# Four of the nine chunks of an input projection moved behind and into the attention, dense-attention branch first

### What does this kernel compute?

```python
def mixer_sublayer(x, pos, w_in, g_q, w_uq, g_kv, w_ukv, w_o_mla, w_o_dsa, w_out):
    c_q, c_kv, k_r, dq, dk, dv, iq, ik, iw, gates = split_cols(x @ w_in)
    y_a = mla_branch(c_q, c_kv, k_r, pos, g_q, w_uq, g_kv, w_ukv) @ w_o_mla
    y_b = dsa_branch(dq, dk, dv, iq, ik, iw, pos) @ w_o_dsa
    g = jax.nn.sigmoid(gates.astype(jnp.float32)).astype(x.dtype)
    merged = g[..., :D_MODEL] * y_a + g[..., D_MODEL:] * y_b
    return merged @ w_out
```

### What does the change do?

Of the nine chunks only the first five (ATT) stay ahead of uq and ukv. The sixth runs in four pieces between the turns of keys and queries. The last three, all gate columns, are cut into 24 pieces of two blocks (six matmuls each); two pieces go into each of the rounds 1 to 12 of the attention loop. PSUM banks are dealt out anew: scores in banks 4 and 5, turned probabilities in 6 and 7, attention outputs of both branches in 0 and 1 in turn, gate chunks in 2 and 3. The chunks are copied raw, and the sigmoids are taken in place after the attention. Turning the latents moves from step 11 of 18 to step 8 of 10, their rests to step 9. Selection rounds 1 to 7 and the selection itself move behind the key turns and into the first attention units. The query rope moves ahead of the ukv evacuation, and the buffer qm of the queries moves from that of xT to that of dT. The MLA heads are turned inside the attention's last rounds, and oa runs for both halves before ob.

```diff
 def mixer_units(l):
-    return ([("in", l, c, k) for c in range(NCH) for k in range(2)] + [("uq", l, 0), ("uq", l, 1), ("ukv", l)]
-            + [(w, l, h) for h in range(2) for w in ("oa", "ob")] + [("out", l, h, k) for k in range(2) for h in range(2)])
+    return ([("in", l, c, k) for c in range(ATT) for k in range(2)] + [("uq", l, 0), ("uq", l, 1), ("ukv", l)]
+            + [("in", l, c, k) for c in range(ATT, NCH) for k in range(2)] + [(w, l, h) for w in ("oa", "ob") for h in range(2)] + [("out", l, h, k) for k in range(2) for h in range(2)])
...
+        def proj_bank(c, t):
+
+            if c < ATT:
+                return bank[(T * c + t) % 4]
+            return bank[(6 if c == ATT else 2) + t]
...
# ScalarE
-                for m in range(2 * NCH):
+                for m in range(2 * ATT):
                     head(m + SPLIT)
                     if m % 2:
-                        chunk(m // 2)
+                        for t in range(T):
+                            chunk_tile(m // 2, t)
...
-                    if m == 11:
+                    if m == 8:
                         latents_turned()
...
+                head(15)
+                head(16)
+                queries_turned(0)
+                dsa_turned(0)
+                chunk_tile(ATT, 0)
+                queries_turned(1)
+                dsa_turned(1)
+                chunk_tile(ATT, 1)
...
+                heads_turned(0)
+                for h in range(2):
+                    sigmoids(h, 0)
+                heads_turned(1)
+                for h in range(2):
+                    sigmoids(h, 1)
...
# VectorE
-                for m in range(2 * NCH):
+                for m in range(2 * ATT):
                     rest(m + SPLIT)
...
                     if m == 7:
                         latents_normed()
-                    if m in (9, 10):
-                        ropes_dsa(m - 9)
-                    if m == 11:
+                        best_keys(range(0, 1))
+                    if m == 8:
+                        for t in range(T):
+                            ropes_dsa(t, True)
+                    if m == 9:
                         latents_rest()
-                    if 8 <= m < 16:
-                        best_keys(range(R * (m - 8) // 8, R * (m - 7) // 8))
-                    if m == 16:
-                        selection()
-                rest(18 + SPLIT)
+                for t in range(T):
+                    ropes_dsa(t, False)
+                rest(13)
+                dve.wait_ge(uq_ev, 4 * (l + 1))
+                for t in range(T):
+                    rope(heads_of(qm[:, t, :], HEADS)[:, :, NOPE:QK], t, HEADS, ROPE, rope32, (qm_roped, T * l + t + 1))
+                rest(14)
...
+                keys_turned(0)
+                rest(15)
+                keys_turned(1)
+                rest(16)
+                best_keys(range(1, 4))
...
                 for u in range(16):
                     maxima(u)
+                    if u == 0:
+                        rest(17)
+                    if u < 4:
+                        best_keys(range(4 + u, 5 + u))
                     if u == 4:
-                        rest(19 + SPLIT)
+                        rest(18)
+                    if u == 5:
+                        selection()
...
+                heads_rest(0)
+                norm_heads(1)
+                rest(23)
+                gate_mla(0)
+                heads_rest(1)
+                rest(24)
+                gate_mla(1)
...
# TensorE
+            def gate_piece(f):
+
+                chunk(ATT + 1 + f // 8, f // 4 % 2, f // 2 % 2, range(f % 2 * 2, f % 2 * 2 + 2))
...
-            for m in range(2 * NCH):
+            for m in range(2 * ATT):
...
-                if m == 11:
+                if m == 8:
                     latents_turn()
             pe.wait_ge(c_rest, T * (l + 1))
...
+            chunk(ATT, 0, 0)
+            keys_turn(0)
+            chunk(ATT, 0, 1)
+            keys_turn(1)
+            queries_turn(0)
+            dsa_turn(0, C_DQ, dq_roped)
+            chunk(ATT, 1, 0)
+            queries_turn(1)
+            dsa_turn(1, C_DK, dsa_roped)
+            chunk(ATT, 1, 1)
...
+            f = 0
             for i in range(16 + 3):
                 if i < 16:
                     qk(i)
+                if 1 <= i < 13:
+                    gate_piece(f)
+                    f += 1
                 if 2 <= i < 18:
                     turn_probs(i - 2)
+                if 1 <= i < 13:
+                    gate_piece(f)
+                    f += 1
                 if i >= 3:
                     pv(i - 3)
+                if i == 17:
+                    pe.wait_ge(proj_ev, base + T * NCH)
+                    heads_turn(0)
...
-            branch("oa", 0, 0)
-            branch("ob", 1, 0)
-            branch("oa", 0, 1)
-            turn_merged(0)
-            branch("ob", 1, 1)
+            pe.wait_ge(o_rest, 4 * l + 2)
+            branch_tile("oa", 0, 0, 0)
+            branch_tile("oa", 0, 0, 1).then_inc(ya_mm, 1)
+            heads_turn(1)
+            branch_tile("oa", 0, 1, 0)
+            branch_tile("oa", 0, 1, 1).then_inc(ya_mm, 1)
+            pe.wait_ge(o_rest, 4 * (l + 1))
+            for t in range(T):
+                branch_tile("ob", 1, 0, t).then_inc(y_mm, 1)
+            for t in range(T):
+                branch_tile("ob", 1, 1, t).then_inc(y_mm, 1)
+                turn_merged(0, t)
```

More of the change, by code:

```diff
@@ L65 @@
 assert STARTS[0] + W >= C_GA
+ATT = 1 + sum(c < C_GA for c in STARTS[1:])
+assert (ATT, NCH) == (5, 9)
 def chunks_to(col):
@@ L170, in build @@
         xT = put("xT", [P, 2, KD, SEQ], r_xT, F32R)
-        qm = put("qm", [P, T, HEADS * QK], r_xT)
         r_proj = region(T * D_IN * 4)
@@ L202, in build @@
         dT = put("dT", [P, 2, 4, SEQ], r_dT)
+        qm = put("qm", [P, T, HEADS * QK], r_dT + 2048)
         qTd, kTd = dT[:, 0], dT[:, 1]
@@ L263, in build @@
         sin_in, trig_done, tables = sem("sin_in_ready"), sem("trig_done"), sem("rope_tables_ready")
-        proj_mm, proj_ev = sem("proj_mm"), sem("proj_evacuated")
+        proj_mm, proj_ev, gates, dq_roped = sem("proj_mm"), sem("proj_evacuated"), sem("gates_ready"), sem("dsa_q_roped")
         idx_roped, dsa_roped, qm_roped = (sem(n) for n in ("idx_roped", "dsa_roped", "qm_roped"))
@@ L364, in slot_before, with gate @@
             return before_ if type(j) is int and before_ < EARLY[0] else before_ + len(EARLY)
+        def proj_bank(c, t):
+            if c < ATT:
+                return bank[(T * c + t) % 4]
+            return bank[(6 if c == ATT else 2) + t]
+        def gate(l, h, t, b):
+            return proj[:, t, (C_GB if b else C_GA) + h * W:(C_GB if b else C_GA) + (h + 1) * W], 8 * l + 4 * b + 2 * h + t + 1
         def halves(n, k, cols):
@@ L673, in head, with chunk_tile, sigmoids @@
                     make_head(act, first + m)
-                def chunk(c):
+                def chunk_tile(c, t):
                     c0, n = CHUNKS[c]
+                    act.wait_ge(proj_mm, T * (NCH * l + c) + t + 1)
+                    act.copy(proj[:, t, c0:c0 + n], proj_bank(c, t)[:, 0:n]).then_inc(proj_ev, 1)
+                def sigmoids(h, b):
                     for t in range(T):
[L678 to L688, removed]
+                        act.wait_ge(proj_ev, T * NCH * (l + 1))
+                        g, _ = gate(l, h, t, b)
+                        act.activation(g, g, ACT.Sigmoid).then_inc(gates, 1)
                 def squares():
@@ L747, in _, with queries_turned, dsa_turned @@
                         act.copy(qm[:, t, h * 384:(h + 1) * 384], bank[4 + 2 * t + h][:, 0:384]).then_inc(uq_ev, 1)
-                head(2 * NCH + 2 + SPLIT)
-                for i in range(2):
+                    head(13 + h)
+                def queries_turned(t):
+                    for h in range(2):
+                        act.wait_ge(mq_tr, 4 * l + 2 * t + h + 1)
+                        act.copy(qTm[:, 4 * h:4 * h + 4, t * P:(t + 1) * P],
+                                 bank[4 + h][0:QK, :].rearrange("p (k s) -> p k s", k=4)).then_inc(mq_ev, 1)
+                def dsa_turned(i):
                     for t in range(T):
@@ L773, in turned_probs @@
                         act.wait_ge(pv_mm, k - NPT + 1)
-                    act.copy(pT[:, u % NPT, :], bank[2 + u % 2][:, 0:384]).then_inc(p_ev, 1)
+                    act.copy(pT[:, u % NPT, :], bank[6 + u % 2][:, 0:384]).then_inc(p_ev, 1)
                 for i in range(16 + 1):
@@ L780, in _, with heads_turned @@
                         turned_probs(i - 1)
-                for m in range(2):
+                    if i == 0:
+                        head(17)
+                    if i == 2:
+                        head(18)
+                    if i in (3, 4):
+                        chunk_tile(6, i - 3)
+                    if i == 5:
+                        head(19)
+                    if i == 6:
+                        head(20)
```

(214 more changed lines are left out.)

2 lines of the change are left out of this document (removed).

### What does the profiler show before the change?

How to read it: one execution, slowest core, us unless ns; L and a number is a source line. 1 busy time by engine, 2 the same in 40 slices (tenths; PEclk the granted TensorE clock), 3 DMA queues, 4 the chain that set the end, 5 groups by cost and what they waited for, 6 DMA issues and landing times.

```text
span 1651.9 us, 20816 instructions
## 1 busy us (share of the span) xinstructions
PE 1599.5 (97%) x7633; PEld 1331.0 (81%) x7634; DVE 1291.6 (78%) x1293; ACT 1017.7 (62%) x931; POOL 58.2 (4%) x55
## 2 busy tenths in 40 slices
PE   7999999999999998999999999999999999999996
PEld 6887788888788777888888888888888888888885
DVE  6786665445687656888888888888888898888887
ACT  5557334343455623776776777776776776776773
POOL 0000000000000000100100100100100100100000
PEclk9999999999999997999999999999999999999998
DMA  9552356555446146699999999999999998999991
GB/s 331 177 179 76 103 192 215 182 188 191 157 147 204 52 154 246 232 369 327 370 377 327 375 371 326 375 370 326 374 369 329 365 379 325 369 379 321 378 373 59
DMA packets 230074, 452.59 MB, mean 274 GB/s; under 512 B 9856, under 2 KB 15488, under 8 KB 230016
## 3 DMA queue, kind: packets, MB, share of 16 engines
q1 hardware_dynamic: 226064, 447.57, 76.0%
q10 hardware_dynamic: 3952, 4.26, 0.9%
HBM read 450.75 MB, written 1.05 MB: 274 GB/s over the span
## 4 chain that ended last, share of the span: by engine, by line
PE 94%; DVE 3%; ACT 1%; DMA 1%; issue 0%; DVEq 0%; SPq 0%; ACTq 0%
PE bank L1284 28%; PE bank L1286 28%; PE bank L1285 28%; PE bank L1654 4%; PE bank L1599 2%; PE bank L1419 1%; ACT split L376 1%; DMA raw<-w_in_dram 1%; PE bank L1587 1%; PE bank L1588 0%; PE bank L1442 0%; PE bank L1441 0%; DVE split L382 0%; DVE xT L814 0%; PE bank L1440 0%
## 5 line engine op out<-in xcount | busy, mean ns | idle before, releaser
L398 DVE TENSOR_TENSOR split<-raw,split 128x2048 fp32r<-128x2048 f32 x327 | 748.7, 2292 | 113.4 <-ACT split L393 113.1
L393 ACT CAST split<-raw 128x2048 fp32r<-128x2048 f32 x327 | 625.8, 1914 | 185.3 <-PE bank L1286 185.3
L1284 PE MATMUL bank<-split,xeT 128*128 128x512 f32 x896 | 354.5, 396 | 1.4 <-DVE xeT L814 1.4
L1286 PE MATMUL bank<-split,xeT 128*128 128x512 f32 x896 | 349.6, 390 | 0.0
L1285 PE MATMUL bank<-split,xeT 128*128 128x512 f32 x896 | 348.9, 389 | 0.0
L376 ACT CAST split<-raw 128x2048 fp32r<-128x2048 f32 (+3 forms) x97 | 176.4, 1819 | 249.4 <-PE bank L1286 247.4
L382 DVE TENSOR_TENSOR split<-raw,split 128x2048 fp32r<-128x2048 f32 (+3 forms) x97 | 210.9, 2177 | 147.6 <-ACT split L376 147.1
L1284 PE MATMUL bank<-split,xT 128*128 128x512 f32 (+2 forms) x544 | 211.4, 389 | 9.1 <-DVE xT L814 5.0
L1285 PE MATMUL bank<-split,xT 128*128 128x512 f32 (+2 forms) x544 | 209.2, 385 | 0.0
L1286 PE MATMUL bank<-split,xT 128*128 128x512 f32 (+2 forms) x544 | 209.1, 384 | 0.0
L1286 PEld LDWEIGHTS bank<-split,xeT 128*128 128x128 f32 x896 | 168.2, 188 | 36.1
(11 more groups left out here) (226 smaller groups left out, 1377.7 us busy)
## 6 DMA issues: line engine op xcount, KB each, us to landing
raw<-moe_w_dram SPq DMA_DIRECT2D x330, 1024.0 KB, 5.8
raw<-w_in_dram SPq DMA_DIRECT2D x32, 1024.0 KB, 5.9
raw<-dense_w_dram SPq DMA_DIRECT2D x30, 1024.0 KB, 5.0
raw<-w_out_dram SPq DMA_DIRECT2D x8, 1024.0 KB, 5.1
early<-moe_w_dram SPq DMA_DIRECT2D x6, 1024.0 KB, 13.0
raw<-w_o_mla_dram SPq DMA_DIRECT2D x4, 1024.0 KB, 5.0
raw<-w_o_dsa_dram SPq DMA_DIRECT2D x4, 1024.0 KB, 5.0
raw<-w_in_dram SPq DMA_DIRECT2D x4, 912.0 KB, 4.6
```

The lines of the kernel that those rows point to most:

```text
L393: act.copy(split[:, n % SPLIT, HEAD, :], landing(n, j)[:, :]).then_inc(heads_made, 1)
L398: dve.tensor_tensor(split[:, n % SPLIT, REST, :], landing(n, j)[:, :], split[:, n % SPLIT, HEAD, :].bitcast(F32), ALU.subtract).then_inc(r ...
L1284: pe.matmul(out_, act_[REST], w[HEAD], start=first, stop=False)
L1286: return pe.matmul(out_, act_[HEAD], w[REST], start=False, stop=last)
```

### What were the times without the change?

| | |
|---|---|
| time, median of 3 runs (lowest to highest) | 1654.79 us (1654.74 to 1655.01) |
| the profiled execution: its time / its span | 1653.62 us / 1651.9 us |
| TensorE matmul busy (PE) | 1599.5 us, 97% |
| VectorE busy (DVE) | 1291.6 us, 78% |
| ScalarE busy (ACT) | 1017.7 us, 62% |
| chain of waits, by engine | PE 94%, DVE 3%, ACT 1%, DMA 1% |

### What was expected?

TensorE was taken to set the time around the change; 14 us saved against 20 to 21 us spent, given as about 5 us net, made 1660 us, likely between 1648 and 1668.

### Did it help?

The edit cost 0.66% of the run time.

The changed kernel takes 1664.39 us (median of 10 runs, 1662.92 to 1666.01) against 1654.76 us: ratio 1.0066, 95% interval 1.0055 to 1.0076, slower by 0.66%. (Some runs of the kernel before are disturbed and take up to 1675 us; the ratios leave them out, except that of the last experiment, in which two of seven are such runs.) Its profiled execution took 1663.22 us, with a span of 1661.5 us.

What follows compares the result with a forecast made beforehand.

Steps and rivals of the forecast that it cites:

- The main cause: Latents' rests behind unit 12's weight rest: TensorE waits for cast, subtraction and ten latent rests, 6.9 us per layer, 14 both.
- One premise: Between turning the latents and their first use: four chunks of projection before the change, one half chunk now.
- Gate products are not hidden in the attention: TensorE is busy through most of the attention, so gate products between its units add to its work; only gaps are saved.
- the 0.1 us that the prediction put on each of 24 changes: Between gate products and attention: an estimated cost of about 0.1 us at each change, 24 changes per layer.
- The 0.7 us per layer expected at the first key turn: At the first key turn: a cost of some 0.7 us per layer.
- The gaps saved: TensorE's gaps at turns, after the last attention unit, in the merge and short waits: 5.5 us saved per layer, 11 both.
- the first product of the dense-attention branch: Running that branch first leaves about 1.5 us of gap at its first product, taken off 7 us per layer.
- The clock: Second layer, 540 to 580 us: some 3 us saved by a fuller TensorE; behind the latent wait 0 to 2 us lost per layer.
- the one term that was read off the instruction order: The latent wait behind unit 12's weight rest: TensorE waits 6.9 us per layer, 14 us in both.
- The opposite outcome named in the prediction: Latent wait half as long through VectorE overlap, changes between products free: 1649 us; chance of faster by over 0.2%: 0.25.

Runs made afterwards that it cites:

- the last experiment: The changed kernel with latents' rests early, DSA key ropes late and selection rounds 1 to 7 in attention units 1 to 6: 1642.26 us, ratio 0.9888.

### Why was the prediction right, and where its terms were off?

The forecast was 1660 us, slower, with 1648 to 1668; the measured time is 1664.39 us, 9.6 us slower instead of 5. The change lost this time because TensorE now waits 7.0 us in each layer for the rests (remainders) of the latents, which VectorE makes late.

**The main cause was named, and its size was right.** The prediction said that the latents' rests now stand behind the weight rest of unit 12 (the weights ukv) and that TensorE would wait 6.9 us per layer for a cast, a subtraction and ten latent rests. It waits 7.0 us, 14.1 us in both layers. One premise was miscounted: between the turns of the latents and their first use stood three chunks of projection before (31.7 us), not four; now it is half a chunk (5.5 us). Put alone into the kernel before, this wait made it 1.08% slower (1670.35 us); with the latents' rests moved ahead of that weight rest and nothing else, so that the wait was taken out of the changed kernel, it gave 8.5 us back (1655.86 us) and not 14, because a wait of 3.5 us per layer came up at the key turn. The full cause is therefore wider than the prediction had it: moving four chunks of projection into and behind the key turns took away the TensorE work that had covered VectorE's ropes, weight rests and selection rounds. With the latents' rests early, the ropes of the DSA keys late and the selection rounds under the attention units, the same change took 1642.26 us, 22 us less than as written and less than the kernel before. So the move of the projection need not cost time; it did because VectorE's work was left in an order that no longer had cover.

**Gate products are not hidden in the attention.** The prediction took TensorE as full there, and that held. The chain of waits of the kernel before has a dense-attention unit every 1.65 us:

```profile
142.47 0.71 PE bank L1419 x4
...
144.13 0.71 PE bank L1419 x4
...
145.78 0.71 PE bank L1419 x4
```

In the changed kernel, with two pieces of six matmuls in each round, it is 4.43 us:

```profile
125.91 0.71 PE bank L1527 x4
126.62 0.24 PE bank L1368
126.86 0.23 PE bank L1369
...
128.01 0.33 PE bank L1780 x3
...
130.34 0.71 PE bank L1527 x4
```

1.65 us and 12 matmuls of 0.23 us make 4.41. So the gate products cost their full time, and the 0.1 us that the prediction put on each of 24 changes between gate products and attention (4.8 us in both layers) is not there. No row stood behind that term, and it failed.

**The key turn.** The 0.7 us per layer expected at the first key turn, also without a row behind it, is not among the waits. The row maxima of the second attention unit took its place with 1.5 us per layer: they stand on VectorE behind the weight rest of unit 17, whose cast comes on ScalarE only after the first exponentials.

**The gaps saved were fewer.** The prediction took 5.5 us per layer. These rows cover the first and the second mixer, from the first product or the statistics to the residual step behind the mixer, first of the kernel before, then of the changed one (length, busy time of TensorE, and so on):

```profile
14.47:220.83 206.36, 199.89 (x1030) 165.78 (x1031) 146.60 (x325) 107.32 (x185) 2.37 (x3) 0.99 0.48 162
416.34:627.09 210.75, 202.46 (x1035) 167.08 (x1033) 148.45 (x312) 106.40 (x184) 5.34 (x8) 0.98 0.42 141
```

```profile
14.21:227.70 213.49, 203.16 (x1030) 169.18 (x1031) 146.53 (x325) 109.49 (x190) 2.37 (x3) 0.97 0.46 157
423.17:636.46 213.29, 200.71 (x1035) 166.14 (x1033) 148.19 (x312) 109.40 (x190) 5.34 (x8) 0.98 0.42 139
```

Length less busy time is the idle time of TensorE: 6.5 and 8.3 us before, 10.3 and 12.6 us now. Without the latent wait of 7.0 us it is 3.3 and 5.6 us now, so 3.2 and 2.7 us were saved and not 5.5 each: 5.9 us where 11 were counted. Behind the attention the first product of the dense-attention branch still comes 1.0 us late, where 1.5 us were expected, and 0.8 us go to the last turned probabilities; the wait of 1.5 us for the row maxima is new.

**The clock moved instead of staying high.** The prediction counted 3 us saved in the second layer and 0 to 2 us lost per layer. In the second layer the low clock left the attention (0.91 and 0.93 became 1.00) and came back behind the latent wait (0.83 from 480 to 500 us); its 1035 matmuls took 1.8 us less in all. In the first layer, which had full clock from 20 to 220 us, it fell to 0.50 from 82 to 86 us, about 2 us lost, and to about 0.8 behind the attention, 1.4 us lost:

```profile
176.00:180.00 4.00, 2.77 (x11) 2.28 (x12) 3.21 (x7) 3.97 (x7) 0.00 (x0) 0.78 0.01 4
180.00:184.00 4.00, 4.00 (x16) 3.16 (x15) 1.88 (x1) 0.68 (x2) 0.00 (x0) 0.80 0.20 52
```

Its 1030 matmuls took 3.3 us more in all. That is why the first mixer lost 7.1 us and the second 2.5. The page "TensorE: Matmul & The Clock Gate" of the Trainium skill (Part 1: The HAM clock gate) says that the clock is set by how busy TensorE has been and is halved after idleness; the trace agrees, with 0.50 behind the 7.0 us wait and 0.99 from 86 us on.

Taken together: 14.1 us of latent wait, less 5.9 us of gaps saved, plus 1.5 us of slower matmuls (3.3 less 1.8) make 9.7 us; the profiled span grew by 9.6. The forecast had 14 us saved and 20 to 21 spent, which is 6 to 7 us and not the 5 that it gave; and with its own 0 to 2 us of clock per layer the cost would have been 20 to 24. The direction came from the one term that was read off the instruction order. That the sum came so near was in part luck: 5 us too much for the gaps and some 4 us too much for the clock stood against 6 us of cost that did not come. The opposite outcome named in the prediction, that VectorE overlaps half of the latent wait, did not come: VectorE was itself idle for 1.77 us in that wait, held by the cast before it.

### What carries over to other kernels?

When TensorE work is moved from one stage into a later one, list what the other engines did under it: that work loses its cover, and it will come up as a wait at the next place where TensorE needs its result. Look in the new order for a result that TensorE needs at once but that an in-order engine makes behind something which itself waits for TensorE's last product; here that was worth 7.0 us in each layer. Taking out the first such wait is not the end: here one of 3.5 us per layer came up further on, and when that was gone another grew from 1.5 to 3.1 us per layer, before the work had been placed where there was cover, and the same change went from 1664.39 to 1642.26 us.

### What did the runs show of the hardware that was not expected?

Products of float32r weights between the float32 products and turns of the attention cost nothing beyond their own time: 4.43 us per round against 1.65 and 12 matmuls of 0.23. Only behind the DSA scores, which use 64 rows of the array, did the first matmul take longer, 0.43 us against 0.23; and there the first such round, 4.77 us (143.62 to 148.39 in the chain), is little more than a unit with DSA scores of the kernel before (1.94 us, 153.22 to 155.16 in its chain) and 12 matmuls of 0.23, 4.70 us. So most of this price was paid before too, by the three turns that followed the scores: they took 0.48 us there, and 0.33 behind MLA scores.

A wait of TensorE cost more than its length. With 14.1 us of waits put into the kernel before, the profiled span grew by 18.2 us (1651.9 to 1670.1): TensorE's idle time by 14.3 us, and the busy time of the same 7633 matmuls by 3.9 us (1599.5 to 1603.4), with the clock at 0.50 behind the first of these waits. With the selection rounds spread over the attention units, which took 6.1 us of waits away, the span fell by 11.0 us (1651.9 to 1640.9), about half of it in the busy time of the matmuls (1602.0 to 1596.4). Not all of that half is shown to belong to those waits, since the clock was higher elsewhere too (1.00 against 0.91 from 160 to 180 us).
